# Input rows of a decoder layer turned by VectorE in 32x32 blocks, from loads in quarter rows

## The edit

The buffer of the input rows gets another shape. Each row of 1024 is loaded as four quarters: quarter q of row r of a group of 32 rows goes to partition 32q+r, by one DMA for each quarter, so there are 16 loads in the place of four. VectorE turns a whole tile in one instruction, in blocks of 32x32, straight into `xT`. TensorE's turns of the input and both copies are gone, and the turns of the keys of the tile before stand behind the projection of the tile. VectorE turns tile t before it copies the keys of tile t-1.

```diff
-        x_in = view(R, "t n", t=NT, n=D)
+        x_in = view(R, "g n", g=T // 32, n=256)
...
             for t in range(NT):
                 n = rows_of(t)
-                pe.wait_ge(x_loaded[0 if t == 0 else 1 if t < 4 else 2 if t < 8 else 3], 16)
-                for j in range(2):
-                    ps = free_banks(pe, ("XT", t, j), [j], "dve" if j == 0 else "act")
-                    for k in range(4):
-                        last = turn(ps[:, k * P:k * P + n], x_in[0:n, t, 4 * j + k:D:KD])
-                    last.then_inc(pe_done, 1)
-                if t >= 1:
-                    emptied(pe, ("FK", t - 1))
-                    for j in range(2):
-                        turn_keys(("KT", t - 1, j), [4 + j], fk[:, t - 1], P, j)
-                emptied(pe, ("XT", t, 0))
-                emptied(pe, ("XT", t, 1))
+                pe.wait_ge(xin_turned, t + 1)
                 w = wslot[0]
                 if t == 0:
                     pe.wait_ge(fk_half, 16)
...
                 rows(("FK", t), [2 + t % 2], "dve", lambda k: xT[:, k, cols_of(t)], fk_rows, n)
+                if t >= 1:
+                    emptied(pe, ("FK", t - 1))
+                    for j in range(2):
+                        turn_keys(("KT", t - 1, j), [4 + j], fk[:, t - 1], P, j)
...
-                sp.dma_start(x_in[:, 0, :], io["x_prompt"][0, 0:P, :]).then_inc(x_loaded[0], 16)
+                def quarter_rows(src, g0, g1, done):
+                    v = src.rearrange("(g r) (q n) -> q r g n", r=32, q=4)
+                    for q in range(4):
+                        sp.dma_start(x_in[32 * q:32 * q + 32, g0:g1, :], v[q]).then_inc(done, 16)
+
+                quarter_rows(io["x_prompt"][0, 0:P, :], 0, 4, x_loaded[0])
...
-                sp.dma_start(x_in[:, 1:4, :], io["x_prompt"][0, P:4 * P, :].rearrange("(t p) n -> p t n", p=P)).then_inc(x_loaded[1], 16)
-                sp.dma_start(x_in[:, 4:8, :], io["x_prompt"][0, 4 * P:8 * P, :].rearrange("(t p) n -> p t n", p=P)).then_inc(x_loaded[2], 16)
-                sp.dma_start(x_in[0:DEC, 8, :], io["x_sample"][0]).then_inc(x_loaded[3], 16)
+                quarter_rows(io["x_prompt"][0, P:4 * P, :], 4, 16, x_loaded[1])
+                quarter_rows(io["x_prompt"][0, 4 * P:8 * P, :], 16, 32, x_loaded[2])
+                quarter_rows(io["x_sample"][0], 32, 33, x_loaded[3])
...
             for t in range(NT):
-                n = rows_of(t)
-                ps = filled(act, ("XT", t, 1)).rearrange("p (k t) -> p k t", t=P)
-                copy_job(("XT", t, 1), xT[:, 4:8, cols_of(t)], ps[:, :, 0:n])
                 if t >= 1:
                     for j in range(2):
                         turned_keys(("KT", t - 1, j), ka, (t - 1) * P, P, j)
...
-            for t in range(NT):
-                n = rows_of(t)
-                ps = filled(dve, ("XT", t, 0)).rearrange("p (k t) -> p k t", t=P)
-                copy_job(("XT", t, 0), xT[:, 0:4, cols_of(t)], ps[:, :, 0:n])
-                copy_rows(("FK", t), fk[0:n, t, :], n)
+            for t in range(NT + 1):
+                if t < NT:
+                    dve.wait_ge(x_loaded[0 if t == 0 else 1 if t < 4 else 2 if t < 8 else 3], 64)
+                    V.transpose(xT[:, :, cols_of(t)].rearrange("p k (g t) -> p g k t", t=32),
+                                x_in[:, 4 * t:4 * t + rows_of(t) // 32, :].rearrange("p g (d k) -> p g k d", k=KD))\
+                        .then_inc(xin_turned, 1)
+                if t > 0:
+                    n = rows_of(t - 1)
+                    copy_rows(("FK", t - 1), fk[0:n, t - 1, :], n)
```

More of the change, by code:

```diff
@@ L269, in build @@
         x_loaded = [sem(f"x_loaded{i}") for i in range(4)]
+        xin_turned = sem("xin_turned")
         w_loaded = [sem(f"w_loaded{i}") for i in range(2)]
@@ L1292, in _ @@
             A(ffe[0:FH, :], ffe[0:FH, :], ACT.Ln, bias=1.0).then_inc(ff_logged, 1)
-            emptied(act, ("XT", NT - 1, 0))
+            act.wait_ge(xin_turned, NT)
             for m in range(4):
```

## What the kernel has to compute

```python
def token_mixer_prompt(x, p):                       # the sample rows go through the same
    zq, zf, zi, zg, fq, fk, fv, ff = split_projection(x @ p['w_in'])
    q, k, v, logf = fox_inputs(fq, fk, fv, ff, p['fbias'])
    ...
    return y, k, v, logf.astype(x.dtype), state.astype(x.dtype)

def hier_moe(x, p):
    ...
    def expert_block(args):
        xr, e = args
        h = jax.nn.silu(xr @ w_gate[e]) * (xr @ w_up[e])
        return h @ w_down[e]
```

## Where the time went without the edit

| what | value |
|---|---|
| time, median of 3 runs | 1796.55 us (1795.26 to 1796.63) |
| span of the profiled execution | 1793.7 us |
| TensorE matmul busy | 1641.8 us (92%), 13607 instructions |
| VectorE busy | 701.9 us (39%), 1150 instructions |
| ScalarE busy | 337.8 us (19%), 764 instructions |
| moved by DMA | 321.95 MB, 179 GB/s over the span, about 420 GB/s in the last third |
| chain that ended last, by line | load of the experts' up weights 15%, matmuls of L937 10%, of L482 6% |
| first 10 us | TensorE busy 4.33 us, DMA 295 GB/s |
| 10 to 80 us | TensorE busy 10.00 us in every 10 us |

### One profiled run, no edit

The page is one execution under the profiler, slowest core; times in us unless marked ns, Lnnn a source line. Parts: engine busy times, 40 slices in busy tenths (PEclk is TensorE's granted clock), DMA queues, the critical chain, the costliest instruction groups (busy, mean ns, idle before and its releaser), DMA issues. The chain is left out here.

```text
span 1793.7 us, 30810 instructions
## 1 busy us (share of the span) xinstructions
PE 1641.8 (92%) x13607; PEld 1016.0 (57%) x13607; DVE 701.9 (39%) x1150; ACT 337.8 (19%) x764; POOL 160.1 (9%) x185
## 2 busy tenths in 40 slices
PE   8999999999999998999998999988989889889850
PEld 4565456666664555445665666675656655556530
DVE  1112557644463454234002333464343333333317
ACT  2342335501010243111001111100110000010006
POOL 0000000000101231000100000003121111111013
PEclk9999999899999999999999999979999989999985
DMA  6171022011101232414011001176999999999988
GB/s 219 51 255 50 1 64 80 1 48 47 59 10 38 69 124 94 167 35 146 9 47 47 12 24 71 71 316 262 421 420 420 423 422 419 424 421 420 425 304 243
DMA packets 71629, 321.95 MB, mean 179 GB/s; under 512 B 13208, under 2 KB 25496, under 8 KB 58944
## 3 DMA queue, kind: packets, MB, share of 16 engines
q1 hardware_dynamic: 49520, 278.69, 39.0%
q0 software_dynamic: 6720, 20.72, 3.7%
q10 hardware_dynamic: 15248, 20.46, 3.5%
HBM read 283.72 MB, written 36.11 MB: 178 GB/s over the span
## 5 line engine op out<-in xcount | busy, mean ns | idle before, releaser
L937 PE MATMUL psum<-arena 128*32 128x256 f32 x5376 | 317.2, 398 | 49.6 <-DMA arena<-in_moe_w_up 43.9
L937 PEld LDWEIGHTS psum<-arena 128*32 128x32 f32 x5376 | 202.0, 115 | 161.8 <-issue 76.0
L482 PE MATMUL psum<-arena 128*128 128x512 f32 x528 | 231.4, 596 | 0.8 <-ACT arena L1263 0.8
L467 PE MATMUL psum<-arena 128*128 128x352 f32 x768 | 229.3, 461 | 0.0
L1563 DVE COPY arena<-psum 128x512 f32<-128x512 f32 (+6 forms) x132 | 82.8, 633 | 347.3 <-PE psum L482 152.5
L467 PEld LDWEIGHTS psum<-arena 128*128 128x128 f32 x768 | 146.4, 191 | 81.3 <-issue 1.3
L482 PEld LDWEIGHTS psum<-arena 128*128 128x128 f32 x528 | 99.7, 191 | 120.2 <-issue 118.5
L1263 ACT ACTIVATE arena<-psum 128x128 f32<-128x128 f32 (+7 forms) x196 | 92.8, 475 | 349.0 <-PE psum L460 290.6
L951 PE MATMUL psum<-arena 128*32 128x256 f32 x2688 | 154.4, 384 | 4.4 <-issue 3.7
L2186 POOL DMA_INDIRECT arena<-x_rows,consts x84 | 79.8, 950 | 700.5 <-DVE arena L1996 350.3
L1986 DVE TENSOR_SCALAR arena<-arena 128x256 f32<-128x256 f32 (+1 forms) x34 | 11.0, 325 | 313.6 <-ACT arena L1498 313.6
(11 more groups left out here) (288 smaller groups left out, 1554.7 us busy)
## 6 DMA issues: line engine op xcount, KB each, us to landing
arena<-in_moe_w_gate SPq DMA_DIRECT2D x32, 2048.0 KB, 31.0
arena<-in_moe_w_down SPq DMA_DIRECT2D x32, 2048.0 KB, 38.0
arena<-in_moe_w_up SPq DMA_DIRECT2D x32, 2048.0 KB, 35.8
arena<-in_w_in SPq DMA_DIRECT2D x6, 2048.0 KB, 8.4
y_blocks<-arena ACTq DMA_DIRECT2D x1, 9216.0 KB, 52.0
y_blocks<-arena ACTq DMA_DIRECT2D x64, 96.0 KB, 23.7
arena<-in_x_prompt SPq DMA_DIRECT2D x9, 512.0 KB, 3.7
y_blocks<-arena ACTq DMA_DIRECT2D x72, 64.0 KB, 25.7
```

The source lines that it names most:

```text
L467: last = mm(ps[:, c * BANK:c * BANK + THIRD], lhs(k), rhs[:, k, c * THIRD:(c + 1) * THIRD], start=(k == 0), stop=(k == KD - 1))
L482: last = mm(ps[0:n, c * 512:(c + 1) * 512], lhs(k), rhs(k)[:, c * 512:(c + 1) * 512], start=(k == 0), stop=(k == KD - 1))
L937: last = mm(out, xeT[:, b, a, k, :], w[:, :, k, j * P:(j + 1) * P], start=(k == 0), stop=(k == KD - 1))
```

## A guess before measuring

TensorE was taken to bound the kernel until about 81 us. A 5.1 us saving plus 1.7 us from an earlier start gave 6.8 us, or 2 us at half rate; weighed about evenly: 1792.0 us, range 1788.5 to 1796.5.

## Measured

New time over old: 1.0013, so close to no change.

The changed kernel takes 1798.24 us (median of 20 runs, 1795.06 to 1801.69) against 1795.78 us for the kernel before (20 runs, 1793.79 to 1799.69): a ratio of 1.0013, 95% interval 1.0007 to 1.0019. So it is slower by 2.5 us, or 0.13%. The profiled executions span 1796.1 and 1793.7 us.

A forecast was written before the change was run, and what follows sets the result against it.

The forecast's parts named there:

- the start of the second tile's projection: On TensorE, 17.89 us before the change; predicted 16.2 us if loads keep their rate, near 21 us if halved.
- one more pair of key turns: At the stage's end, key turns that stood before the second tile's projection now stand behind it, adding 0.92 us.
- each input turn removed saves 0.92 us a tile: On TensorE, removing the input turns takes away half of the 1.85 us of turns per full tile: 0.92 us.
- the forecast's terms: From the second projection on: six full tiles at 0.92 us, about 0.5 at the short tile, less 0.92: 5.1 us.
- VectorE turns a tile in 2.04 us: VectorE's turn of 128x1024, estimated at 2.04 us and in TensorE's shadow from the third tile on.
- The first tile gains nothing: First tile's projection took 8.60 us against 7 us later because its weights landed late, so no saving was counted there.
- the sum: Gain of 5.1 us after the second projection's start plus 1.7 us from starting earlier: 6.8 us; at half rate 2 us.
- The loads keep their rate or fall to half: Input loads in quarter rows: full rate gains 6.8 us, half rate leaves 2 us; both weighed about evenly.
- the half-rate case: Input loads at half rate: 0.5 MB and 1.5 MB come 1.3 and 3.7 us later, leaving 2 us gain; about even.
- Waits shift the work: Unstated assumption on TensorE: a late second projection was counted as a shift only, with no slower matmuls behind it.
- A shift reaches the end whole: The closing expert-weight stream, 15% of the chain of waits, gets buffers from TensorE's earlier work, so the whole shift should arrive.
- The strongest way to slower: Quarter loads at a quarter of the rate, second tile 15 us late, kernel 1806 us; slower overall was given 0.06.

The follow-up runs named there:

- both edits: Changed kernel with tile 1 loaded alone ahead of tiles 2 and 3, and tile 7's keys turned before the short tile's projection: 1790.52 us, ratio 0.9970.

## Afterwards

### Why the prediction was wrong

The main cause of the measured loss is the late landing of the second tile's rows. In the change, SyncE's queue writes 32 partitions at a time and moves 200 GB/s where it moved 404, so the 1.5 MB of tiles 1 to 3 landed at 21.2 us instead of 14.0. TensorE stood idle for 4.4 us, the second projection started at 23.3 us instead of 17.9, and it took 1.7 us more at a lower clock. With nothing changed but the order of the loads, tile 1 alone ahead of tiles 2 and 3, the kernel went from 1.0013 to 0.9979 of the kernel before.

The step of the prediction that failed first is the start of the second tile's projection, put at 16.2 us or near 21 us and measured at 23.3. The other is the end of the stage, where one more pair of key turns was put at 0.92 us; from the short tile's projection to the next stage it took 4.57 us more.

The forecast was 1792.0 us with a range up to 1796.5; the kernel took 1798.24. Point by point:

- **TensorE bounds the stage and each input turn removed saves 0.92 us a tile: right, and a little small.** From the third tile's projection to the short tile's it took 46.5 us instead of 52.6, 6.06 us less, where the forecast's terms give 5 x 0.92 + 0.5 = 5.1. The turns between two projections fell from 1.85 to 0.88 us, and those ahead of the short tile from 1.99 to 0.96.
- **VectorE turns a tile in 2.04 us, hidden from the third tile on: right.** It took 2.0 us, and no projection waited for it from the third tile on.
- **The first tile gains nothing, as its weights land late: right, but it lost, which the sum left out.** Its projection waited for weights until 9.56 us, started 1.95 us later than before and ended at about 18.9 us, later than both 16.2 and 17.9. So the start at 16.2 us could not be reached even with the rows on time; with tile 1 loaded alone ahead it was 19.36 us. With the old kernel's loads cut into 1 KB pieces the first projection started at 9.20 us, and cut into 32 partitions of 4 KB pieces at 8.02, so most of this goes with the small pieces.
- **The loads keep their rate or fall to half, each about as likely, and half of the forecast's gain hung on that: they fell to half.** With the old kernel's loads cut into 32 partitions of 4 KB pieces, the rate was 211 GB/s; with 1 KB pieces on all 128 partitions it was 350. The Trainium skill, SBUF — State Buffer, section "Door 1: The DMA port swizzle", says that DMA bandwidth depends on how many of SBUF's 16 ports the partitions reach, and that 32 partitions next to each other reach 8. By that rule the halved rate was the case to expect, and the trace agrees, with 204 and 211 GB/s against 404.
- **In the half-rate case the second projection starts near 21 us: it started at 23.3.** The sum had the rows landing at 19.0 us; they landed at 21.2. In the old kernel with loads of 32 partitions in 4 KB pieces they were there at 18.7, so the small pieces come on top of the narrow loads. In the first 10 us the changed kernel moved 243 GB/s, that kernel 275 and the kernel before 295. The 0.32 MB between the first two cost an estimated 1.6 us at 204 GB/s; where the other 0.9 us go stays open.
- **Waits shift the work, they do not slow it: not said, but the sum was built on it, and wrong.** Behind 4.4 us without a matmul the granted clock was 0.50 for part of 24 to 28 us, which is 1.2 GHz, and the 16 matmuls took 8.83 us instead of 7.09. With the wait reduced to 0.23 us they took 7.13 us.
- **Moving the key turns behind the projection costs only their 0.92 us: wrong.** For the last pair, ScalarE's copies out of PSUM are no longer covered by the short tile's projection. The next matmuls waited 2.15 us for the PSUM bank that these copies empty and then took 5.43 us instead of 3.75 at a lower clock. With the last pair turned first again, they took 3.75 us and the next stage started 2.1 us earlier; with this put right and tile 1 loaded first, the time was 0.9970 of the kernel before, at 1790.5 us.
- **A shift reaches the end whole: only partly.** The stage ended 4.69 us late and the attention 2.08 us late. In all eight kernels that were profiled the clock falls to 0.50 in the attention's last part; before, it fell at 341.7 us, and in the two kernels that were over 4 us late it fell only at 352, so that about 8 us less ran at the low level. Shifts of -1.1 to +2.7 us left the fall between 341.5 and 344.7 us and went through to the attention's end to within 0.6 us; with both edits the fall was at 342.7 us, the stage ended 3.08 us early and the attention 4.72 us early. In the Trainium skill, TensorE: Matmul & The Clock Gate, Part 1, the chip's look at TensorE's activity is called free-running, so that it does not start anew with a kernel. That fits a fall that moves in a jump; no run here tests it by itself. From the attention's end on, the shift did go through whole: 1431.8 us to the end of the span before and 1432.1 us after.
- **The strongest way to slower, a quarter of the rate and 1806 us, did not happen.** What did was milder and had more parts. Its sum is off too: 15 us late counts from the start at 16.2 us, while the 5.1 us saved count from 17.9, so by its own terms the start is 13 us late and the time 1805 us.

What stays open: the timed medians and the profiles do not agree to the last 2 us. With tile 1 loaded first the stage ended 1.05 us earlier than before, and the median was 3.6 us lower, with an interval of 2.2 to 5.4. Part of it is the choice of the run: the one profiled with tile 1 loaded first took 1795.09 us, 2.2 us over its kernel's median of 1792.86. The profiles do not show where the rest comes from.

### What to carry to other kernels

Cutting a load by partitions is not free even when the bytes stay the same: here 32 partitions at a time halved the rate, and that matters exactly where a consumer waits for the first rows, so what is needed first should be a small load of its own. When work leaves an engine that bounds a stage, look at the stage's first and last tiles, where copies and loads are no longer covered; the saving of the middle tiles (6.1 us) was lost once at the first tiles (6.2 us), and the last ones cost another 4.6. And price an idle gap of TensorE with the slower matmuls behind it, not with the gap alone.

### What the hardware showed beyond that

- In the changed kernel a wait of 4.4 us cost another 1.7 us in the projection behind it, and one of 2.15 us another 1.7 us in the 64 small matmuls behind it, both with a granted clock of 0.50 that came about a microsecond after the work had begun again. With half of the quarter loads on ScalarE's queue, the wait was as long (4.36 us), but the clock was at 0.50 from 21.0 us, while TensorE still stood idle, and the projection from 22.86 us took 2.5 us more than its 7.09 in the kernel before. So equal waits did not cost the same.
- Issues of the quarter loads on SyncE took 0.75 us at the median and up to 3.6 us each, in the changed kernel's trace:

```profile
L1008 SPq DMA_DIRECT2D arena<-in_x_prompt x12: 392/752/3602, 0.8 to 16.4; - x12
```

- With half of the quarter loads on ScalarE's queue, these were issued from 8.6 us on, beside a busy SyncE queue, but moved data only from about 15 us on; the two queues did not share from the start. From 16 to 20 us they moved 345 GB/s together, one to partitions 0 to 63 and the other to 64 to 127, where SyncE's queue alone had moved 173 to 200.
